# Norm weights applied to the turned rows as column scales, in a one-chip decoder block kernel

### What does this kernel compute?

```python
def rmsnorm(x, g):
    return x * rsqrt(mean(x * x, axis=-1) + EPS) * g

x = x + rmsnorm(mix, g_mix_post)                 # mix = concat(pool_out, m_out) @ w_out
h = rmsnorm(x, g_xattn_pre)
x = x + rmsnorm(cross_attention(h, rmsnorm(mem, g_mem), wq, wk, wv, wo), g_xattn_post)
h = rmsnorm(x, g_ffn_pre)
x = x + rmsnorm((silu(h @ w_gate) * (h @ w_up)) @ w_down, g_ffn_post)
```

### Which lines change?

`g_xattn_pre` and `g_ffn_pre` are now loaded once, early, as columns (`g_pre`, channel on the partition). `turn_rows` transposes the residual rows `x_own` themselves, and the weights are applied as a per-partition scale when the turned rows are split into high and low parts: ScalarE and VectorE do this in four instructions of 128x128 for each half where there was one of 128x512. The products of weights (`join_gains`), the weighted own rows (`gain_rows`) and the second scaling pass fall away. The loads that GpSimd issues are ordered anew: `g_mix_post` and `x_own` sooner, `g_xattn_post` and `g_ffn_post` into places of their own, and neither pre weight broadcast over the partitions any more.

```diff
@@ -362,26 +362,25 @@
             nc.gpsimd.affine_select(out=cap[:, 0:P], in_=cap[:, 0:P], compare_op=ALU.is_ge, fill=LOW, base=0,
                                     pattern=[[1, P]], channel_multiplier=-1).then_inc(consts, 1)
 
+            g.wait_ge(k_done, 4)
+            for a, name in enumerate(("g_xattn_pre", "g_ffn_pre")):
+                g.dma_start(g_pre[:, a], t[name].rearrange("(k p) -> p k", p=P),
+                            allow_slow_non_contiguous=True).then_inc(ld_pre, 16)
             g.wait_ge(k_done, 4 * LAST)
             g.dma_start(spare[:, 3072:4096], t["inv_count"].partition_broadcast(P)).then_inc(ld_inv, 16)
             g.wait_ge(silu_done, HEADS * BLOCKS)
             for to, grp in zip(w_pool, range(4)):
                 g.dma_start(to, t["w_pool"][:, grp]).then_inc(ld_inv, 16)
+            g.wait_ge(used, MK_A)
+            g.dma_start(post_gains[0], t["g_mix_post"].partition_broadcast(P)).then_inc(ld_gain[0], 16)
+
+            g.wait_ge(weights_own, HEADS)
+            g.dma_start(x_own, t["x_own"].rearrange("i p n -> p i n")).then_inc(ld_own, 16)
             g.wait_ge(s_done, HEADS)
-            for a, name in ((0, "g_mix_post"), (1, "g_xattn_pre")):
-                g.wait_ge(used, MK_A + 1 + a)
-                g.dma_start(gain[:, a], t[name].partition_broadcast(P)).then_inc(ld_gain[a], 16)
-
-            g.wait_ge(n_done, TT)
-            g.wait_ge(used, MK_A + 4)
-            g.dma_start(x_own, t["x_own"].rearrange("i p n -> p i n")).then_inc(ld_own, 16)
-
-            g.wait_ge(gained_ready, TT)
-            g.dma_start(gain[:, 1], t["g_ffn_pre"].partition_broadcast(P)).then_inc(ld_gain[1], 16)
-            g.wait_ge(x_ready, 2 * TT)
-            g.dma_start(gain[:, 0], t["g_xattn_post"].partition_broadcast(P)).then_inc(ld_gain[0], 16)
-            g.wait_ge(x_ready, 4 * TT)
-            g.dma_start(gain[:, 0], t["g_ffn_post"].partition_broadcast(P)).then_inc(ld_gain[0], 16)
+            g.wait_ge(used, MV_U + 2)
+            g.dma_start(post_gains[1], t["g_xattn_post"].partition_broadcast(P)).then_inc(ld_gain[1], 16)
+            g.wait_ge(used, FF_U + 12)
+            g.dma_start(post_gains[2], t["g_ffn_post"].partition_broadcast(P)).then_inc(ld_gain[2], 16)
 
         def need(n):
 
...
@@ -767,11 +766,11 @@
             def turn_rows(s, i):
 
                 for half in range(2):
-                    pe.wait_ge(h_ready, 4 * s + 2 * i + half + 1)
+                    pe.wait_ge(x_ready, 4 * s + 2 * i + half + 1)
                     for k in range(4):
                         at = (4 * half + k) * P
                         ins = nc.tensor.transpose(ps[:, H_BANK[s][i] + half, k * P:(k + 1) * P],
-                                                  row_bufs[i][:, at:at + P], ident[:])
+                                                  x_own[:, i, at:at + P], ident[:])
                     ins.then_inc(h_turned, 1)
 
             memory_keys(0)
...
@@ -1240,11 +1239,14 @@
                 row_guess(X_STAT[s], i, x_guess)
 
             def split_rows(s, i):
+                act.wait_ge(ld_pre, 32)
                 for half in range(2):
                     act.wait_ge(h_turned, 4 * s + 2 * i + half + 1)
-                    nc.scalar.activation(turned[:, 0, 4 * half:4 * half + 4, token(i)],
-                                         ps[:, H_BANK[s][i] + half].rearrange("p (k n) -> p k n", k=4),
-                                         ACT.Copy).then_inc(h_hi, 1)
+                    for k in range(4):
+                        kk = 4 * half + k
+                        ins = nc.scalar.activation(turned[:, 0, kk, token(i)], ps[:, H_BANK[s][i] + half, k * P:(k + 1) * P],
+                                                   ACT.Copy, scale=g_pre[:, s, kk:kk + 1])
+                    ins.then_inc(h_hi, 1)
 
             def keep_rx(s):
                 act.wait_ge(rx_spread, s + 1)
...
@@ -1653,21 +1655,6 @@
                 hi, lo = (pair_of(mem_k, pair, low) for low in range(2))
                 nc.vector.tensor_tensor(lo, key_rows[pair % 2], hi.bitcast(F32), ALU.subtract).then_inc(key_lo, 1)
 
-            def join_gains(s):
-
-                for gain_sem in ld_gain:
-                    dve.wait_ge(gain_sem, 16 * (s + 1))
-                nc.vector.tensor_tensor(both_gains[s], gain[:, 0], gain[:, 1], ALU.mult).then_inc(gains_ready, 1)
-
-            def gain_rows(s):
-
-                if s:
-                    dve.wait_ge(x_ready, 2 * TT)
-                else:
-                    dve.wait_ge(ld_own, 16)
-                for i in range(TT):
-                    nc.vector.tensor_tensor(gained[s][:, i], x_own[:, i], gain[:, 1], ALU.mult).then_inc(gained_ready, 1)
-
             post(17)
             for i in range(TT):
                 n_ps, two = by_pair(N_BANK[i]), heads_pair(den[:, i])
...
@@ -1711,21 +1696,13 @@
                 own.after(newton_column(nc, own, stat(5), stat(3), stat(1), stat(4), 1.0 / D, stat(2)))
                 return stat(5)
 
-            def scale_y(s, i, half, by):
+            def scale_y(s, i, half):
 
                 at = half_of(half)
-                dve.wait_ge(ld_gain[0], 16 * (s + 1))
+                dve.wait_ge(ld_gain[s], 16)
                 dve.wait_ge(y_squared, 4 * s + 2 * i + half + 1)
-                return nc.vector.tensor_tensor(scaled_rows[i][:, at], ps[:, Y_BANK[s][i] + half], by[:, at], ALU.mult)
-
-            def next_input(s, i):
-
-                r = newton_row(Y_STAT[s], i, y_guess, TT * s + i + 1)
-                dve.wait_ge(gained_ready, TT * s + i + 1)
-                for half in range(2):
-                    at = half_of(half)
-                    nc.vector.scalar_tensor_tensor(row_bufs[i][:, at], scaled_rows[i][:, at], r, gained[s][:, i, at],
-                                                   ALU.mult, ALU.add).then_inc(h_ready, 1)
+                return nc.vector.tensor_tensor(scaled_rows[i][:, at], ps[:, Y_BANK[s][i] + half], post_gains[s][:, at],
+                                               ALU.mult)
 
             def residual(s, i):
 
...
@@ -1743,31 +1720,31 @@
 
             def low_rows(s, i, half):
                 dve.wait_ge(h_hi, 4 * s + 2 * i + half + 1)
-                at = slice(4 * half, 4 * half + 4)
-                nc.vector.tensor_tensor(turned[:, 1, at, token(i)],
-                                        ps[:, H_BANK[s][i] + half].rearrange("p (k n) -> p k n", k=4),
-                                        turned[:, 0, at, token(i)].bitcast(F32), ALU.subtract).then_inc(h_lo, 1)
+                for kk in range(4 * half, 4 * half + 4):
+                    k = kk % 4
+                    ins = nc.vector.scalar_tensor_tensor(turned[:, 1, kk, token(i)],
+                                                         ps[:, H_BANK[s][i] + half, k * P:(k + 1) * P],
+                                                         g_pre[:, s, kk:kk + 1], turned[:, 0, kk, token(i)].bitcast(F32),
+                                                         ALU.mult, ALU.subtract)
+                ins.then_inc(h_lo, 1)
 
             def sub_layer(s):
                 end = (MK_B, FF_U)[s]
-                dve.wait_ge(gains_ready, s + 1)
-                both, post_gain = both_gains[s], gain[:, 0]
-                scale_y(s, 0, 0, both)
-                own.after(scale_y(s, 0, 1, both))
-                next_input(s, 0)
-                dve.wait_ge(h_ready, 4 * s + 2)
-                scale_y(s, 0, 0, post_gain)
-                own.after(scale_y(s, 0, 1, post_gain))
+                if s == 0:
+                    dve.wait_ge(ld_own, 16)
+                scale_y(s, 0, 0)
+                own.after(scale_y(s, 0, 1))
+                newton_row(Y_STAT[s], 0, y_guess, TT * s + 1)
+                residual(s, 0)
                 if s == 0:
                     post(end)
-                residual(s, 0)
-                scale_y(s, 1, 0, both)
+                scale_y(s, 1, 0)
                 post(end + (2 if s else 3))
                 low_rows(s, 0, 0)
                 low_rows(s, 0, 1)
-                own.after(scale_y(s, 1, 1, both))
-                next_input(s, 1)
-                dve.wait_ge(h_ready, 4 * s + 4)
+                own.after(scale_y(s, 1, 1))
+                newton_row(Y_STAT[s], 1, y_guess, TT * s + 2)
+                residual(s, 1)
                 if s == 0:
                     post(end + 5)
                     low_rows(s, 1, 0)
```

More of the change, by code:

```diff
@@ L195, in program @@
         m_rs = sb("m_rs", [P, 2])
+        g_pre = sb("g_pre", [P, 2, KT])
         gate_sets = sb("gates", [P, 2, BT, 2 * HEADS])
@@ L229, in program @@
         junk, scaled_rows = late[:, 6144:7168], (late[:, 7168:8192], late[:, 3072:4096])
-        both_gains = late[:, 0:D], spare[:, 0:D]
-        gained = [ap[:, D:3 * D].rearrange("p (i n) -> p i n", i=TT) for ap in (late, spare)]
         rx_rows = u[:, HALO:HALO + OWN]
@@ L240, in program @@
         gain = k_t[:].rearrange("p h n -> p (h n)").rearrange("p (a n) -> p a n", a=2)
```

(26 more changed lines are left out.)

### What does the profiler show before the change?

The page is one execution under the profiler, slowest core; times in us unless marked ns, Lnnn a source line. Parts: engine busy times, 40 slices in busy tenths (PEclk is TensorE's granted clock), DMA queues, the critical chain, the costliest instruction groups (busy, mean ns, idle before and its releaser), DMA issues.

```text
span 597.8 us, 9790 instructions; the slowest of 8 cores (593.4 to 597.8 us)
## 1 busy us (share of the span) xinstructions
PE 583.5 (98%) x3884; PEld 533.8 (89%) x3884; DVE 419.0 (70%) x699; ACT 297.4 (50%) x500; POOL 8.1 (1%) x24
## 2 busy tenths in 40 slices
PE   6999999999999999999899999999999999999995
PEld 5988998999899889889689998889989999999994
DVE  3749857736753699987799786878675566656654
ACT  5584741463254254646465564647554434443443
POOL 1000000000000001000000000000000000000000
PEclk9899999999999999999999999999999999999999
DMA  8934031022011115537846635435665655565611
GB/s 229 255 86 112 30 106 36 2 71 71 0 41 67 37 35 140 160 106 222 261 133 231 212 115 198 147 112 201 215 195 194 198 190 177 181 202 182 187 60 70
DMA packets 23052, 81.71 MB, mean 137 GB/s; under 512 B 2720, under 2 KB 2720, under 8 KB 23008
## 3 DMA queue, kind: packets, MB, share of 16 engines
q1 hardware_dynamic: 21600, 76.59, 40.3%
q0 software_dynamic: 1264, 4.46, 2.8%
q10 hardware_dynamic: 144, 0.05, 0.0%
HBM read 80.04 MB, written 1.05 MB: 136 GB/s over the span
## 4 chain that ended last, share of the span: by engine, by line
PE 87%; DVE 5%; DMA 4%; ACT 2%; issue 1%; SPq 0%; DVEq 0%; ACTq 0%
PE ps L430 21%; PE ps L432 21%; PE ps L431 20%; PE ps L441 8%; PE ps L442 7%; PE ps L899 4%; DMA raw<-in_w_out 2%; PE ps L539 2%; DMA raw<-in_x 2%; PE ps L525 1%; DVE conv L1492 1%; PE ps L569 1%; PE ps L773 1%; PE ps L555 1%; DVE conv L1560 0%
## 5 line engine op out<-in xcount | busy, mean ns | idle before, releaser
L1364 DVE TENSOR_TENSOR w_slots<-raw,w_slots 128x1024 fp32r<-128x1024 f32 x58 | 69.5, 1221 | 24.8 <-ACT w_slots L997 24.7
L1364 DVE TENSOR_TENSOR v_slots<-raw,v_slots 128x1024 fp32r<-128x1024 f32 (+1 forms) x59 | 70.5, 1222 | 19.2 <-ACT v_slots L997 19.0
L997 ACT ACTIVATE w_slots<-raw 128x1024 fp32r<-128x1024 f32 x58 | 59.3, 1049 | 4.6 <-DMA raw<-in_wq 3.1
L997 ACT ACTIVATE v_slots<-raw 128x1024 fp32r<-128x1024 f32 (+1 forms) x59 | 60.1, 1050 | 1.2 <-DMA raw<-in_wo 1.1
L430 PE MATMUL ps<-turned,w_slots 128*128 128x256 f32 x184 | 52.2, 284 | 0.0
L432 PE MATMUL ps<-turned,w_slots 128*128 128x256 f32 x184 | 52.1, 283 | 0.0
L431 PE MATMUL ps<-turned,w_slots 128*128 128x256 f32 x184 | 52.0, 283 | 0.0
L431 PE MATMUL ps<-turned,v_slots 128*128 128x256 f32 x168 | 47.1, 280 | 0.0
L432 PE MATMUL ps<-turned,v_slots 128*128 128x256 f32 x168 | 47.1, 280 | 0.0
L430 PE MATMUL ps<-turned,v_slots 128*128 128x256 f32 x168 | 47.0, 280 | 0.0
L441 PE MATMUL ps<-v_slots,late_slots 128*128 128x264 f32 x192 | 46.9, 287 | 0.0
(11 more groups left out here) (342 smaller groups left out, 1590.1 us busy)
## 6 DMA issues: line engine op xcount, KB each, us to landing
raw<-in_w_gate SPq DMA_DIRECT2D x22, 512.0 KB, 3.7
raw<-in_w_up SPq DMA_DIRECT2D x22, 512.0 KB, 4.5
raw<-in_w_down SPq DMA_DIRECT2D x22, 512.0 KB, 4.1
raw<-in_x SPq DMA_DIRECT2D x15, 512.0 KB, 4.3
raw<-in_wk SPq DMA_DIRECT2D x8, 512.0 KB, 3.8
raw<-in_w_out SPq DMA_DIRECT2D x8, 512.0 KB, 8.3
raw<-in_wq SPq DMA_DIRECT2D x8, 512.0 KB, 3.9
raw<-in_wv SPq DMA_DIRECT2D x8, 512.0 KB, 4.6
```

Of the source, the lines that this page charges most:

```text
L997: ins = nc.scalar.activation(hi, data, ACT.Copy)
L1364: ins = nc.vector.tensor_tensor(lo, data, hi.bitcast(F32), ALU.subtract)
```

### How fast was the old version?

| | before |
|---|---|
| median of 3 runs | 598.28 us |
| the profiled execution's own time | 599.66 us |
| its span, slowest core (0) | 597.8 us (cores: 593.4 to 597.8) |
| TensorE busy | 583.5 us (98%) |
| VectorE busy | 419.0 us (70%) |
| ScalarE busy | 297.4 us (50%) |
| granted clock of TensorE, core 0 | 0.996 |
| chain that ended last | PE 87%, DVE 5%, DMA 4%, ACT 2%, issue 1% |

### What was predicted before the run?

TensorE was taken to bound the kernel where the change acts, with gain only in the w_out stage: 1.5 us net on the slowest core less 0.3 us new waiting, about 1.3 us, giving 597.0 us, range 595.2 to 599.0.

### Faster or slower?

The kernel now needs 0.56% more time.

| | before | after |
|---|---|---|
| median | 598.5 us (598.12 to 600.0, 4 runs) | 602.82 us (601.87 to 619.73, 4 runs) |
| ratio after to before | | 1.0056, 95% interval 1.0037 to 1.0075 |
| span of the profiled execution, slowest core | 597.8 us (core 0) | 601.1 us (core 7) |
| TensorE / VectorE / ScalarE busy | 583.5 / 419.0 / 297.4 us | 586.1 / 406.0 / 301.2 us |

The 619.73 us run was disturbed (two cores of one die at a granted clock of 0.946) and is not in the ratio.

The account below looks back on a forecast made before the run.

Parts of the forecast that it names:

- the change issues the own rows sooner, when there is room: w_out stage, 285 to 302 us: relieves the late w_out loads, so core 0's largest TensorE gap, 1.73 us, closes.
- 1.5 us of gain: w_out stage: net gain on the slowest core, core 0 from 597.8 to 595.4 us, core 2 to 596.3.
- 0.3 us of new waiting: Stage 1, split of the turned rows from 402.53 us: four smaller instructions per half are slower, TensorE waits 0.3 us.
- core 2 (597.1 us) as the one left to set the time: w_out stage: core 2, only 0.81 us idle, gives 0.8 us and sets the time at 596.3 us.
- The gaps at the last w_out units: w_out stage, core 0, 285 to 302 us: TensorE idle 2.41 us, largest gap 1.73 us, expected to close.
- the join of the weights: VectorE between the last two w_out units: 1.22 us of work that goes, helping close the gap.
- the broadcast that are gone: w_out load stretch: one 512 KB weight broadcast removed from beside the w_out loads, which took a median 8.3 us.
- The VectorE time saved past 302 us: From 302 us to the tail: core 0's TensorE has no gap, so the VectorE work removed buys nothing by itself.
- The tiny column loads of the pre weights: Part of the strongest opposing case: many tiny column elements hold up weight or x units TensorE needs; 599.8 us.
- the early own rows might hold up weights that TensorE needs: Opposing case, first w_out units: costs more than the gap gives, 599.8 us; slower by over 0.2% given 0.15.

### Why was the prediction wrong?

The forecast was 597.0 us, faster by 0.2%, with a range from 595.2 to 599.0; the measured ratio is 1.0056, slower by some 3.4 us (0.0056 of 598.5), outside the range.

**Main cause.** The 1 MB load of the own rows was moved from about 283 us to 268 us, where it runs beside the load of the second of the eight units of w_out. On core 7 that unit landed 8.48 us after its issue instead of 5.15. ScalarE and VectorE wait for it in program order ahead of the squares and the norm of the head outputs. So the norm, and behind it the low part of the third unit, came about 3 us later; TensorE stood for 3.04 us at that part, and then ran at half its clock. Moving this load alone in the old kernel gives a ratio of 1.0077 (1.0053 to 1.0100); putting it alone back in the changed kernel gives 0.9988 (0.9968 to 1.0007).

**The step that failed** was that the change issues the own rows sooner, when there is room, and so only closes a gap. Only the DMA load of the stretch was weighed, not who stood behind each transfer. There was room in so far as TensorE could be fed: with the own rows still early, and only the second unit taken out of the way of the squares and the norm, the kernel runs at 0.9966 (0.9949 to 0.9983) and TensorE has no gap in the stage. The late own rows had delayed the last units, for which TensorE waited 1.0 us on core 7; the early ones delay a unit that a chain of three engines hangs on. The unit's landing went from 5.15 us beside 512 KB to 8.48 beside 1 MB, and to 11.33 on one core beside both. On core 7, 190 pieces of the own rows moved between 271 and 274 us and none of the weight stream; the other cores show such a stretch too. The Trainium skill says in "DMA: Bandwidth & Descriptors" (Queues, rings and completion order) that each DMA engine takes turns between the queues that have work, and drains a whole packet of typically 9 to 17 descriptors from one before it switches. The own rows are 256 pieces of 4 KB, by estimate 16 for each of the 16 engines, which would be one such packet; the trace is in line with that, but no run here separates it from other reasons for the late start of the weight stream.

**The term left out of the sum** was the clock. Within the 3.04 us wait core 7's granted clock fell to 0.50, 1.2 instead of 2.4 GHz, and stayed there to about 294 us: from 287.75 to 294.26 us TensorE did twelve 512-column matmuls and eight transposes in 6.51 us. At the pitch of 0.233 us that it has at full clock, and 0.79 us for the transposes (as in the kernel before), these take 3.6 us. The half clock cost 2.9 us, as much as the gap. "TensorE: Matmul & The Clock Gate" in the Trainium skill (Wait — 56ns, not 53.3ns?) has a 512-column matmul every 427 ns at 1.2 GHz; the trace shows 0.43 us. Core 7 is the dear case: cores 0, 2 and 5, which waited 3.0, 3.0 and 3.8 us, had a mean granted clock of 0.90 from 285 to 302 us against its 0.80, so they spent about half as long at half clock. The other four waited 0.2 to 1.4 us and kept 1.00.

**The sum that holds, core 7:** 3.0 us gap and 2.9 us half clock, less 1.0 us of waits for late w_out units that are gone, less 1.0 us of a wait for the value products' low part (`late_slots`) that is gone too, plus 0.4 us of a new wait behind wo, less 0.3 us that the core was ahead when its first w_out matmul began (281.77 us against 282.07), comes to 4.0 us. Its span grew by 3.9, from 597.2 to 601.1. The slowest core's grew by 3.3, as that was core 0 before, with 597.8.

**The forecast's own sum.** It took 1.5 us of gain less 0.3 us of new waiting as about 1.3 us, where they make 1.2. It also took core 2 (597.1 us) as the one left to set the time and passed over core 7 (597.2 us), which did set it in the profiled execution of the changed kernel. Neither slip decides the outcome.

**What was right.** The gaps at the last w_out units did close: no core of the changed kernel waits there, and with the early gap removed too the whole stage has none. It took the move of the own rows, not only the join of the weights and the broadcast that are gone: with the own rows put back late, core 7 still waited 1.5 us for a late unit. The VectorE time saved past 302 us was forecast to buy nothing, and core 0 had no wait there to lose. Core 7 had one of 1.0 us, which is gone; that the saved work removed it is not shown, as it is gone on core 7 too in the old kernel with only the own rows moved. The row split in four pieces instead of one made TensorE wait 0.4 us behind wo, forecast 0.3. The tiny column loads of the pre weights cost nothing visible: TensorE's busy time from 20 to 262 us is 241.69 us on core 7, 241.68 before. That the early own rows might hold up weights that TensorE needs was named in the prediction, with 599.8 us and a chance of 0.15; the price was too low, as no gap of 3 us and no clock stood in it.

### What carries over to other kernels?

A load moved to where the DMA engines have room can still hurt: for each transfer that it will run beside, follow who waits for it in program order, and what is queued behind that wait on the same engine. Where an in-order engine stands at a late unit that nobody needs yet, put the work that others need ahead of it; here this was worth about 0.9% (ratios 1.0056 and 0.9966) with every load issued at the same place in the program. Price a new gap of TensorE with the clock that may follow it: on core 7 the half clock added 2.9 us to a 3.0 us wait.

### What was not expected of the hardware?

The granted clock fell around one gap in a stream of otherwise gapless work: TensorE stood 3.04 us on core 7, and some 6 us of matmuls followed at 0.50. In the kernel before, TensorE's longest gap in this stage was 1.73 us, and the clock stayed at 1.00. How long the half clock lasted did not go by the length of the gap: after 3.8 us on core 5 it was back at 1.00 by 292 us, after 3.04 on core 7 only by about 294. In the kernel before with the early own rows the clock was already granted 0.50 from 290 us, in the middle of a 5.7 us gap, and was still 0.50 at 296.

The weight stream's queue moved nothing for 2 to 4 us on every core of the changed kernel (on core 7 from 270 to 274 us), while a 1 MB load that GpSimd had issued 0.9 us ahead of a 512 KB weight unit went through its own queue.
